# The first two chunks of three projections done in two sweeps, in one step of a hybrid decoder trunk

## Chip, cores and metric

The kernel runs on one NeuronCore of a Trainium2 chip (trn2). The time is the device time of one execution in microseconds (us), and smaller is better. TensorE is called PE in the profile, VectorE DVE, ScalarE ACT, GpSimd POOL, and SP is the queue that issues most transfers.

## The reference, cut to what matters

One inference step of a small trunk of two layers, for 256 prompt tokens and 32 sample tokens (8 sequences of 4) together: T = 288 columns. Layer 0 mixes tokens with gated linear attention (GLA), layer 1 with a recurrent block (RG-LRU), and behind each mixer stands a PEER block that picks experts by product keys. Each of these four sublayers begins with the same two steps, an RMS norm with a scale and a shift from the conditioning vector, and a projection of the normed activations by a dense weight matrix:

```python
hm = rms_norm(x, gain) * (1 + sc) + sh      # D_MODEL = 1024, x is tokens x 1024
gla:   q, k, v, g, lr = split(hm @ gla_w_in)     # 3072 columns, 24 chunks of 128, and 16 of lr
peer:  q = hm @ w_q[i]                           # 2048 columns, 16 chunks (wq0, wq1)
rg:    y_br, x_br = split(hm @ rg_w_in)          # 2560 columns, 20 chunks (rg_in)
```

The change concerns the projections `wq0` (PEER of layer 0), `rg_in` and `wq1` (PEER of layer 1).

## The kernel before, in words

Everything is float32, and a product is made more exact than one pass of PE by splitting both factors into a high part in PE's own format and the rest, the low part. Three products are made: high weight by high activation, high weight by low activation, low weight by high activation. The fourth, low by low, is left out. `three` (line 1213) issues these three matmuls for one block of 128 inputs, as lines 1216, 1217 and 1218, each 128x128 by 128x288.

**The weights.** A chunk is 128 output columns of the weight matrix, 128x1024 numbers, in which the eight blocks of 128 inputs (`KD` = 8, index `kk`) lie side by side. SP loads chunks into the ring `raw` of four slots. ACT makes the high part of chunk c (`high`, line 790, traced as L793, `w_hi<-raw`), DVE subtracts to get the low part (`low`, L1771, `w_lo<-raw,w_hi`). Both `w_hi` and `w_lo` have two slots, so chunk c+2 can be made only when PE has finished chunk c: ACT waits for `split_used`, which PE raises with the last matmul of a chunk, then copies chunk c out of PSUM (L804, in `rg_in` L1140) and only then makes the high part of chunk c+2. DVE waits for `hi_done` and raises `lo_done`, for which PE waits before chunk c+2.

**The norm.** PE sums squares (L1229), ACT takes the root, DVE refines it (L1793 to L1795). Then, block by block, DVE scales (L1809), ACT adds the shift and rounds to the high activations `hid_hi` (L856, raises `hh_ready`), and DVE subtracts to get `hid_lo` (L1813, raises `hl_ready`). The 32 sample columns are done by POOL for all blocks at once; ACT rounds them (L854, also `hh_ready`), POOL subtracts (L599, raises `smp_low`). DVE scales two blocks ahead of its subtraction.

**What PE does beside it.** Behind the squares PE does `gap_sums` (L1247): 64 matmuls for one sixth of a layer's conditioning product, two such groups before `wq0` and `rg_in`, one before `wq1`. Their sums are turned afterwards in halves: ACT copies a half into `ada_row` (`gap_half`, L767), PE transposes it (`ada_turn`, L1255) between two chunks, and only when a half has been transposed does ACT copy the next. DVE adds a bias (`gap_mods`). In the kernel before, the first transposes stand behind chunks 0, 1, 2 and 3 (`wq1`: 0 and 1).

**The order on PE before.** For a projection behind a norm PE waits for `smp_low`, then goes chunk by chunk. In chunk 0 it waits before block kk for `hl_ready` of that block:

```python
for kk in range(KD):
    if first and s == 0 and norm is not None:
        pe.wait_ge(hl_ready, LOW_BEFORE[name] + kk + 1)
    last = three(pu[:, s, 0:T], slice(kk * P, kk * P + P), kk, hid_hi[:, kk, :], hid_lo[:, kk, :], s, KD)
last.then_inc(split_used, 1)
```

`project` (line 1284) does this for `wq0` and `wq1`, with the rest of the chunks in a hardware loop of four chunks a turn; `rg_chunk` (line 1677) for `rg_in`, all 20 chunks in straight code, in the order of `RG_PLAN`. PSUM tile `pu` has four banks; chunk c uses bank c mod 4. ACT's side is `project` (line 795) with its `group`, and `rg_step` (line 1142); both are left as they are. There the order on ACT for c = 2, 3, 4 is: copy chunk c-2 out, high part of chunk c, `gap_half`. In `rg_in` DVE also does a convolution of one finished chunk (`conv_tile`, L2286 and L2290) behind each `low`.

Of the kernel before, what the change touches and what calls it, by code (L numbers as in the profile page):

```python
# [24 lines left out]
P = 128  # L25
D = 1024
KD = D // P
SEQ = 256
NB, NT = 8, 4
T = SEQ + NB * NT  # L30
# [87 lines left out]
STREAM, SPLIT, LOWS, BANKED, RAW = {}, {}, {}, {}, {}  # L118
# [27 lines left out]
def build_step(nc, xt, ct, par, con, ada, gla_in, w_lr, w_gate2, gla_out, wq, keys, u_tab, u_rows, v_tab, rg_in, gates,  # L146
               rg_out, rg_tail, gla_state, h_state, conv_state,
               y_out, gla_p_out, gla_s_out, h_out, conv_p_out, conv_s_out):
    with ExitStack() as ctx:
# [3 lines left out]
        def sem(name):  # L153
            return ctx.enter_context(nc.semaphore(name))
# [3 lines left out]
        hid_hi, hid_lo = hid_split[:, 0:KD, :], hid_split[:, KD:2 * KD, :]  # L158
        raw = sb("raw", [P, RING, D])
        w_hi = sb("w_hi", [P, 2, D], F32R)  # L160
        w_lo = sb("w_lo", [P, 2, D], F32R)
# [127 lines left out]
        pu = ctx.enter_context(nc.psum_tensor("pu", [P, 4, 512], F32))  # L289
# [19 lines left out]
        def gap_turned(g):  # L309

            return pm[:, GAP_BANK[g], 2 * P:4 * P]
# [12 lines left out]
        lo_done = sem("lo_done")  # L324
        split_used = sem("split_used")
        raw_used = sem("raw_used")
        gate_used = sem("gate_used")
        pu_evac = sem("pu_evac")
# [6 lines left out]
        smp_low = sem("smp_low")  # L335
# [49 lines left out]
        LOW_BEFORE = {"gla_in": 0, "gla_out": KD, "wq0": 2 * KD, "rg_in": 3 * KD, "rg_out": 4 * KD, "wq1": 5 * KD}  # L385
        HIGH_BEFORE = {"gla_in": 0, "gla_out": KD + 1, "wq0": 2 * KD + 2, "rg_in": 3 * KD + 3, "rg_out": 4 * KD + 4,
                       "wq1": 5 * KD + 4}
# [11 lines left out]
        counts = {name: c for name, c, _ in SEGMENTS}  # L399
# [810 lines left out]
        def _(pe):  # L1210
            mm = pe.matmul

            def three(out, cols, kk, r_hi, r_lo, s, n_k, stop=True):
                s2 = s % 2

                mm(out, w_hi[:, s2, cols], r_hi, start=(kk == 0), stop=False)  # L1216
                mm(out, w_hi[:, s2, cols], r_lo, start=False, stop=False)  # L1217
                return mm(out, w_lo[:, s2, cols], r_hi, start=False, stop=(stop and kk == n_k - 1))  # L1218

            def chunk(out, s2):  # L1220

                for kk in range(KD):
                    last = three(out, slice(kk * P, kk * P + P), kk, hid_hi[:, kk, :], hid_lo[:, kk, :], s2, KD)
                return last
# [27 lines left out]
            def ada_turn(g, half, turned):  # L1252

                pe.wait_ge(ada_row_ready, 2 * g + half + 1)
                pe.transpose(turned[:, half * P:half * P + P], ada_row[:], ident).then_inc(ada_tr, 1)  # L1255
# [25 lines left out]
                pe.wait_ge(hrep_done, 1)  # L1281
                gap_sums(UV_ADA)

            def project(name, norm=None, gaps=()):
                l0, u0 = LOWS[name], BANKED[name]
                if norm is None:
                    pe.wait_ge(hh_ready, HIGH_BEFORE[name] + 1)
                    pe.wait_ge(hl_ready, LOW_BEFORE[name] + 1)
                else:
                    pe.wait_ge(smp_low, norm + 1)  # L1290

                def group(i, first):
                    for s in range(4):
                        pe.wait_ge(lo_done, i * 4 + (l0 + s + 1))
                        if not first or u0 + s >= 4:
                            pe.wait_ge(pu_evac, i * 4 + (u0 + s - 3))
                        for kk in range(KD):
                            if first and s == 0 and norm is not None:
                                pe.wait_ge(hl_ready, LOW_BEFORE[name] + kk + 1)
                            last = three(pu[:, s, 0:T], slice(kk * P, kk * P + P), kk, hid_hi[:, kk, :], hid_lo[:, kk, :], s, KD)  # L1300
                        last.then_inc(split_used, 1)
                        if first and s < 2 * len(gaps):
                            ada_turn(gaps[s // 2], s % 2, gap_turned(gaps[s // 2]))

                group(0, True)
                with pe.Fori(1, counts[name] // 4) as i:
                    group(i, False)

            def peer(lay):
                gaps = (11,) if lay else (5, 6)  # L1310
# [310 lines left out]
            for j in range(24):  # L1621
# [11 lines left out]
                for kk in range(KD):  # L1633
                    if j == 0:
                        pe.wait_ge(hl_ready, kk + 1)
                    last = three(pu[:, j % 2, 0:T], slice(kk * P, kk * P + P), kk, hid_hi[:, kk, :], hid_lo[:, kk, :], j, KD)
# [35 lines left out]
            pe.wait_ge(mod_ready, 8)  # L1672
            for g in (8, 9):
                gap_sums(g)
            pe.wait_ge(smp_low, 3)

            def rg_chunk(c):

                pe.wait_ge(lo_done, LOWS["rg_in"] + c + 1)
                pe.wait_ge(pu_evac, BANKED["rg_in"] + c - 3)  # L1680
                for kk in range(KD):
                    if c == 0:
                        pe.wait_ge(hl_ready, LOW_BEFORE["rg_in"] + kk + 1)
                    last = three(pu[:, c % 4, 0:T], slice(kk * P, kk * P + P), kk, hid_hi[:, kk, :], hid_lo[:, kk, :], c, KD)
                last.then_inc(split_used, 1)

            def rg_gate(gate):

# [16 lines left out]

            for kind, c in RG_PLAN:
                if kind == "w":
                    rg_chunk(c)
                    if c < 4:
                        ada_turn(8 + c // 2, c % 2, gap_turned(8 + c // 2))  # L1710
                else:
                    if c == 0:
                        pe.wait_ge(mod_ready, 10)
                    rg_gate(c)
# [754 lines left out]
```

## Time and profile before

| | us |
|---|---|
| median of 3 runs | 2045.02 |
| lowest and highest of them | 2042.82 and 2045.97 |
| the profiled execution, as timed | 2046.68 |
| its span in the trace | 2044.9 |
| PE busy in it | 1998.0 (98%) |
| DVE, ACT, POOL busy | 1400.1, 1244.8, 833.8 |
| granted PE clock, mean | 0.993 of full |

The span is counted from the first to the last instruction. All times inside the trace below are us from the span's start. A timeline row has: start, duration, engine, line, operation, what it writes and reads, shapes, count, and in brackets the idle time of the engine just before it and what ended it. Matmuls overlap in the pipe, so the pace of PE is the distance between starts, not the duration.

### The profile page before, as it was taken

What the parts mean: (1) busy time and instruction counts of PE and PEld (TensorE: products, weight loads), DVE (VectorE), ACT (ScalarE), POOL (GpSimd) and SP (SyncE); (2) the same over time, 40 slices, a digit from 0 to 9 for tenths busy, and PEclk for the clock granted to TensorE, in tenths of its full rate; (3) what the DMA queues carried; (4) which work ended last, traced back from release to release, by engine and by line L of the source; (5) the groups of instructions that cost most, each with busy time, mean ns of one, the idle gap of its engine ahead of it and who ended that gap; (6) DMA issues with size and microseconds to landing.
All of it is one profiled execution on the core that took longest, in us unless ns stands there. A gap on an engine that the chain in (4) does not pass through costs nothing.

```text
span 2044.9 us, 41062 instructions
## 1 busy us (share of the span) xinstructions
PE 1998.0 (98%) x14242; PEld 1773.0 (87%) x14242; DVE 1400.1 (68%) x2782; ACT 1244.8 (61%) x2184; POOL 833.8 (41%) x452
## 2 busy tenths in 40 slices
PE   7999999999999999999999999999999999999998
PEld 4778899999999877777778889999999997777776
DVE  3436569955666687778776754997566667877785
ACT  3544445556777677677654634555677777767774
POOL 0010027884777422233212400888577752222330
PEclk8999999999999999999999999999999999999999
DMA  8856755665555689999947554566655558888883
GB/s 314 285 197 246 282 175 163 186 190 194 158 159 154 187 296 312 353 313 325 331 149 248 165 189 145 164 185 191 201 155 159 158 163 300 294 303 291 304 291 113
DMA packets 125466, 459.55 MB, mean 225 GB/s; under 512 B 14016, under 2 KB 14544, under 8 KB 124352
## 3 DMA queue, kind: packets, MB, share of 16 engines
q1 hardware_dynamic: 102976, 377.14, 57.2%
q0 software_dynamic: 21504, 79.53, 10.7%
q10 hardware_dynamic: 896, 1.76, 0.2%
q8 instruction: 47, 0.77, 0.2%
q14 instruction: 43, 0.35, 0.0%
HBM read 449.93 MB, written 8.44 MB: 224 GB/s over the span
## 4 chain that ended last, share of the span: by engine, by line
PE 90%; DVE 4%; DMA 4%; ACT 1%; issue 1%; SPq 0%; POOL 0%; DVEq 0%; ACTq 0%
PE pu L1360 12%; PE pu L1355 12%; PE pm L1431 12%; PE pm L1433 12%; PE pm L1432 12%; PE pu L1356 11%; PE pu L1216 4%; PE pu L1218 3%; PE pu L1217 3%; PE pm L1390 3%; DMA arena<-in_ada 1%; PE pm L1701 1%; DVE w_lo L1771 1%; DMA raw<-in_gla_in 1%; DMA raw<-in_gla_out 1%; PE pm L1324 1%
## 5 line engine op out<-in xcount | busy, mean ns | idle before, releaser
L793 ACT ACTIVATE w_hi<-raw 128x1024 fp32r<-128x1024 f32 x600 | 633.2, 1055 | 425.5 <-PE pm L1433 220.6
L1771 DVE TENSOR_TENSOR w_lo<-raw,w_hi 128x1024 fp32r<-128x1024 f32 x372 | 457.5, 1230 | 376.3 <-ACT w_hi L793 365.7
L1355 PE MATMUL pu<-hid_split,w_hi 128*128 128x256 f32 x2048 | 492.3, 281 | 1.3 <-ACT w_hi L793 1.3
L1356 PE MATMUL pu<-hid_split,w_hi 128*128 128x256 f32 x2048 | 491.1, 279 | 0.0
L1431 PE MATMUL pm<-w_hi,hid_split 128*128 128x512 f32 x1024 | 404.0, 394 | 2.6 <-DVE hid_split L2060 2.6
L1433 PE MATMUL pm<-w_lo,hid_split 128*128 128x512 f32 x1024 | 402.7, 393 | 0.0
L1432 PE MATMUL pm<-w_hi,hid_split 128*128 128x512 f32 x1024 | 401.7, 392 | 0.0
L1355 PEld LDWEIGHTS pu<-hid_split,w_hi 128*128 128x128 f32 x2048 | 385.9, 188 | 2.4 <-ACT w_hi L793 1.5
L1356 PEld LDWEIGHTS pu<-hid_split,w_hi 128*128 128x128 f32 x2048 | 385.1, 188 | 0.0
L643 POOL TENSOR_TENSOR w_lo<-raw,w_hi 128x1024 fp32r<-128x1024 f32 x128 | 306.1, 2391 | 153.2 <-ACT w_hi L793 153.2
L615 POOL TENSOR_TENSOR w_lo<-raw,w_hi 128x1024 fp32r<-128x1024 f32 x104 | 249.5, 2400 | 178.7 <-ACT w_hi L793 178.6
L1360 PE MATMUL pu<-hid_split,w_lo 128*128 128x256 f32 x2048 | 295.4, 287 | 0.3 <-POOL w_lo L615 0.3
L1360 PEld LDWEIGHTS pu<-hid_split,w_lo 128*128 128x128 f32 x2048 | 260.6, 189 | 0.5 <-POOL w_lo L615 0.5
L1431 PEld LDWEIGHTS pm<-w_hi,hid_split 128*128 128x128 f32 x1024 | 192.1, 188 | 70.4 <-issue 17.4
L1216 PE MATMUL pu<-hid_split,w_hi 128*128 128x288 f32 x736 | 227.8, 310 | 11.1 <-DVE w_lo L1771 3.4
L1433 PEld LDWEIGHTS pm<-w_lo,hid_split 128*128 128x128 f32 x1024 | 192.4, 188 | 44.1
L929 ACT ACTIVATE oh_w<-oh_eq,sel_w 128x128 f16<-128x128 f16 x512 | 163.9, 391 | 103.6 <-PE pm L1390 103.6
L1432 PEld LDWEIGHTS pm<-w_hi,hid_split 128*128 128x128 f32 x1024 | 192.7, 188 | 33.5
L1217 PE MATMUL pu<-hid_split,w_hi 128*128 128x288 f32 x736 | 219.5, 298 | 0.0
L1218 PE MATMUL pu<-hid_split,w_lo 128*128 128x288 f32 x736 | 218.8, 297 | 0.0
L630 POOL DMA_INDIRECT arena<-in_v_tab,coef x64 | 110.1, 1720 | 219.8 <-DVE arena L2086 174.6
L630 POOL DMA_INDIRECT arena<-in_u_rows,coef x64 | 76.4, 1194 | 237.2 <-ACT arena L980 235.7
(283 smaller groups left out, 2563.2 us busy)
## 6 DMA issues: line engine op xcount, KB each, us to landing
raw<-in_u_tab SPq DMA_DIRECT2D x256, 512.0 KB, 3.6
raw<-in_v_tab SPq DMA_DIRECT2D x256, 512.0 KB, 3.9
arena<-in_ada SPq DMA_DIRECT2D x56, 512.0 KB, 6.4
raw<-in_wq SPq DMA_DIRECT2D x32, 512.0 KB, 3.7
raw<-in_gla_in SPq DMA_DIRECT2D x24, 512.0 KB, 4.7
raw<-in_ada SPq DMA_DIRECT2D x24, 512.0 KB, 5.9
raw<-in_rg_in SPq DMA_DIRECT2D x20, 512.0 KB, 4.2
arena<-in_ada SPq DMA_DIRECT2D x8, 1024.0 KB, 16.8
```

Of the source, the lines that this page charges most:

```text
L643: pool.tensor_tensor(w_lo[:, c % 2, :], raw[:, slot, :], w_hi[:, c % 2, :].bitcast(F32), ALU.subtract).then_inc(lo_pool, 1)
L793: act.activation(w_hi[:, s2, :], raw[:, s4, :], ACT.Copy).then_inc(hi_done, 1)
L1216: mm(out, w_hi[:, s2, cols], r_hi, start=(kk == 0), stop=False)
L1217: mm(out, w_hi[:, s2, cols], r_lo, start=False, stop=False)
L1218: return mm(out, w_lo[:, s2, cols], r_hi, start=False, stop=(stop and kk == n_k - 1))
L1355: mm(pu[:, s, 0:SEQ], w_hi[:, s % 2, kk * P:kk * P + P], hid_hi[:, kk, 0:SEQ], start=(kk == 0), stop=False)
L1356: mm(pu[:, s, 0:SEQ], w_hi[:, s % 2, kk * P:kk * P + P], hid_lo[:, kk, 0:SEQ], start=False, stop=False)
L1360: last = mm(pu[:, s, 0:SEQ], w_lo[:, s2, kk * P:kk * P + P], hid_hi[:, kk, 0:SEQ], start=False, stop=(kk == KD - 1))
L1431: mm(out, hid_lo[:, s, tok], w_hi[:, s % 2, cols], start=start, stop=False)
L1432: mm(out, hid_lo[:, 4 + s, tok], w_hi[:, s % 2, cols], start=False, stop=False)
L1433: last = mm(out, hid_lo[:, s, tok], w_lo[:, s % 2, cols], start=False, stop=stop)
L1771: tt_(w_lo[:, s2 if l2 is None else l2, :], raw[:, s4, :], w_hi[:, s2, :].bitcast(F32), ALU.subtract).then_inc(lo_done, 1)
```

## The change

In `wq0`, `rg_in` and `wq1` the first two chunks are done together by a new function, `first_two`. Its first sweep goes over both chunks with the two products that need only the high activations (high weight and low weight), with PSUM sums left open in banks 0 and 1; before block kk of chunk 0 it waits for `hh_ready` of that block (a count that includes the sample columns). The second sweep adds the product with the low activations, eight matmuls a chunk, behind `smp_low` and `hl_ready`. Each chunk raises `split_used` with its last matmul of the second sweep. The transposes between chunks move by one chunk: they stand behind chunks 1, 2, 3 and 4 (`wq1`: 1 and 2). In `project` chunks 2 to 7 are written out straight, and the loop has two turns in place of three. The number of matmuls is unchanged.

```diff
--- before.py
+++ after.py
@@ -1281,30 +1281,47 @@
                 pe.wait_ge(hrep_done, 1)
                 gap_sums(UV_ADA)
 
-            def project(name, norm=None, gaps=()):
+            def first_two(name, norm):
+
+                l0, u0, n_high = LOWS[name], BANKED[name], HIGH_BEFORE[name]
+                for s in range(2):
+                    pe.wait_ge(lo_done, l0 + s + 1)
+                    pe.wait_ge(pu_evac, u0 + s - 3)
+                    for kk in range(KD):
+                        cols = slice(kk * P, kk * P + P)
+                        if s == 0:
+                            pe.wait_ge(hh_ready, n_high + kk + 2)
+                        mm(pu[:, s, 0:T], w_hi[:, s, cols], hid_hi[:, kk, :], start=(kk == 0), stop=False)
+                        mm(pu[:, s, 0:T], w_lo[:, s, cols], hid_hi[:, kk, :], start=False, stop=False)
+                pe.wait_ge(smp_low, norm + 1)
+                for s in range(2):
+                    for kk in range(KD):
+                        if s == 0:
+                            pe.wait_ge(hl_ready, LOW_BEFORE[name] + kk + 1)
+                        last = mm(pu[:, s, 0:T], w_hi[:, s, kk * P:kk * P + P], hid_lo[:, kk, :], start=False, stop=(kk == KD - 1))
+                    last.then_inc(split_used, 1)
+
+            def project(name, norm, gaps):
                 l0, u0 = LOWS[name], BANKED[name]
-                if norm is None:
-                    pe.wait_ge(hh_ready, HIGH_BEFORE[name] + 1)
-                    pe.wait_ge(hl_ready, LOW_BEFORE[name] + 1)
-                else:
-                    pe.wait_ge(smp_low, norm + 1)
-
-                def group(i, first):
+
+                def turn_gap(n):
+
+                    if 0 <= n < 2 * len(gaps):
+                        ada_turn(gaps[n // 2], n % 2, gap_turned(gaps[n // 2]))
+
+                def one(i, s):
+                    pe.wait_ge(lo_done, i * 4 + (l0 + s + 1))
+                    pe.wait_ge(pu_evac, i * 4 + (u0 + s - 3))
+                    chunk(pu[:, s, 0:T], s).then_inc(split_used, 1)
+
+                first_two(name, norm)
+                turn_gap(0)
+                for c in range(2, 8):
+                    one(c // 4, c % 4)
+                    turn_gap(c - 1)
+                with pe.Fori(2, counts[name] // 4) as i:
                     for s in range(4):
-                        pe.wait_ge(lo_done, i * 4 + (l0 + s + 1))
-                        if not first or u0 + s >= 4:
-                            pe.wait_ge(pu_evac, i * 4 + (u0 + s - 3))
-                        for kk in range(KD):
-                            if first and s == 0 and norm is not None:
-                                pe.wait_ge(hl_ready, LOW_BEFORE[name] + kk + 1)
-                            last = three(pu[:, s, 0:T], slice(kk * P, kk * P + P), kk, hid_hi[:, kk, :], hid_lo[:, kk, :], s, KD)
-                        last.then_inc(split_used, 1)
-                        if first and s < 2 * len(gaps):
-                            ada_turn(gaps[s // 2], s % 2, gap_turned(gaps[s // 2]))
-
-                group(0, True)
-                with pe.Fori(1, counts[name] // 4) as i:
-                    group(i, False)
+                        one(i, s)
 
             def peer(lay):
                 gaps = (11,) if lay else (5, 6)
@@ -1672,17 +1689,13 @@
             pe.wait_ge(mod_ready, 8)
             for g in (8, 9):
                 gap_sums(g)
-            pe.wait_ge(smp_low, 3)
+            first_two("rg_in", 2)
 
             def rg_chunk(c):
 
                 pe.wait_ge(lo_done, LOWS["rg_in"] + c + 1)
                 pe.wait_ge(pu_evac, BANKED["rg_in"] + c - 3)
-                for kk in range(KD):
-                    if c == 0:
-                        pe.wait_ge(hl_ready, LOW_BEFORE["rg_in"] + kk + 1)
-                    last = three(pu[:, c % 4, 0:T], slice(kk * P, kk * P + P), kk, hid_hi[:, kk, :], hid_lo[:, kk, :], c, KD)
-                last.then_inc(split_used, 1)
+                chunk(pu[:, c % 4, 0:T], c % 2).then_inc(split_used, 1)
 
             def rg_gate(gate):
 
@@ -1705,9 +1718,10 @@
 
             for kind, c in RG_PLAN:
                 if kind == "w":
-                    rg_chunk(c)
-                    if c < 4:
-                        ada_turn(8 + c // 2, c % 2, gap_turned(8 + c // 2))
+                    if c >= 2:
+                        rg_chunk(c)
+                    if 1 <= c < 5:
+                        ada_turn(8 + (c - 1) // 2, (c - 1) % 2, gap_turned(8 + (c - 1) // 2))
                 else:
                     if c == 0:
                         pe.wait_ge(mod_ready, 10)
```

## Rows read from the trace of the kernel before

**Rows 1.** The page: span, and chain that ended last by engine
```profile
span 2044.9 us, 41062 instructions
...
PE 90%; DVE 4%; DMA 4%; ACT 1%; issue 1%; SPq 0%; POOL 0%; DVEq 0%; ACTq 0%
```

**Rows 2.** Timeline of PE around the start of wq0
```profile
224.72 3.64 PE L1247 MATMUL pm<-arena,cond 128*9 128x256 f32 x64 [0.37 <-DMA arena<-in_ada]
228.29 0.40 PE L1216 MATMUL pu<-hid_split,w_hi 128*128 128x288 f32 x1
...
231.46 0.30 PE L1218 MATMUL pu<-hid_split,w_lo 128*128 128x288 f32 x1
...
231.62 0.38 PE L1216 MATMUL pu<-hid_split,w_hi 128*128 128x288 f32 x1
...
234.92 0.38 PE L1216 MATMUL pu<-hid_split,w_hi 128*128 128x288 f32 x1
```

**Rows 3.** Timeline of PE at the start of rg_in
```profile
1065.09 0.40 PE L1216 MATMUL pu<-hid_split,w_hi 128*128 128x288 f32 x1
...
1069.18 0.38 PE L1216 MATMUL pu<-hid_split,w_hi 128*128 128x288 f32 x1
...
1072.47 0.38 PE L1216 MATMUL pu<-hid_split,w_hi 128*128 128x288 f32 x1
```

**Rows 4.** Timeline of PE around the start of wq1
```profile
1205.49 3.64 PE L1247 MATMUL pm<-arena,cond 128*9 128x256 f32 x64
1211.14 0.37 PE L1216 MATMUL pu<-hid_split,w_hi 128*128 128x288 f32 x1 [2.01 <-DVE hid_split L1813]
...
1214.62 0.44 PE L1217 MATMUL pu<-hid_split,w_hi 128*128 128x288 f32 x1
1214.86 0.44 PE L1218 MATMUL pu<-hid_split,w_lo 128*128 128x288 f32 x1
...
1220.16 0.38 PE L1216 MATMUL pu<-hid_split,w_hi 128*128 128x288 f32 x1
```

**Rows 5.** Timeline of PE: two other long waits, and the matmul behind the first
```profile
1106.96 0.40 PE L1216 MATMUL pu<-hid_split,w_hi 128*128 128x288 f32 x1 [1.72 <-DVE w_lo L1771]
1107.20 0.30 PE L1217 MATMUL pu<-hid_split,w_hi 128*128 128x288 f32 x1
...
1164.85 0.37 PE L1216 MATMUL pu<-hid_split,w_hi 128*128 128x288 f32 x1 [1.73 <-DVE hid_split L2357]
```

**Rows 6.** Timeline of ACT in wq0: last high activations, then its work behind chunk 0
```profile
229.81 0.51 ACT L856 ACTIVATE hid_split<-arena,mod 128x256 fp32r<-128x256 f32 x1 [0.28 <-DVE arena L1809]
...
231.79 0.41 ACT L804 ACTIVATE arena<-pu 128x288 f32<-128x288 f32 x1 [1.30 <-PE pu L1218]
232.10 1.05 ACT L793 ACTIVATE w_hi<-raw 128x1024 fp32r<-128x1024 f32 x1
233.05 0.27 ACT L767 ACTIVATE ada_row<-pm 128x128 f32<-128x128 f32 x1
```

**Rows 7.** Timeline of DVE in wq0: the low part of chunk 2
```profile
233.19 1.22 DVE L1771 TENSOR_TENSOR w_lo<-raw,w_hi 128x1024 fp32r<-128x1024 f32 x1 [2.22 <-ACT w_hi L793]
```

**Rows 8.** Timeline of ACT in rg_in: last high activations; chunk 6 copied out
```profile
1067.43 0.51 ACT L856 ACTIVATE hid_split<-arena,mod 128x256 fp32r<-128x256 f32 x1 [0.28 <-DVE arena L1809]
...
1088.94 0.41 ACT L1140 ACTIVATE arena<-pu 128x288 f32<-128x288 f32 x1 [1.84 <-PE pu L1218]
```

**Rows 9.** Timeline of ACT in wq1: high sample columns, last high activations
```profile
1209.48 0.42 ACT L854 ACTIVATE hid_split<-arena 128x256 fp32r<-128x256 f32 x1
...
1214.59 0.51 ACT L856 ACTIVATE hid_split<-arena,mod 128x256 fp32r<-128x256 f32 x1 [0.28 <-DVE arena L1809]
```

**Rows 10.** Timeline of DVE in rg_in: the low part of chunk 7
```profile
1087.30 1.23 DVE L1771 TENSOR_TENSOR w_lo<-raw,w_hi 128x1024 fp32r<-128x1024 f32 x1
```

**Rows 11.** Busy time by stretch in wq1: PE, PEld, DVE, ACT, POOL, clock, DMA, GB/s
```profile
1212.60:1216.10 3.50, 3.47 (x13) 3.20 (x14) 3.14 (x8) 1.81 (x5) 0.00 (x0) 0.53 0.57 231
```

**Rows 12.** Timeline of PE in GLA, just before a second stretch at half clock
```profile
166.03 1.99 PE L1512 MATMUL pm<-arena 64*128 64x256 f32 x8 [1.18 <-DVE arena L1849]
```

## The prediction

> **What bounds the kernel now.** I read the page first. PE is busy for 98% of the span and is 90% of the chain that ended last [rows 1], so time that PE gains or loses is the time of the kernel, unless a later wait swallows it. The profiled execution took 2046.68 us, 1.8 us more than its span, and stands 1.66 us above the median of 2045.02 us. The sums below are made on its trace and then put on the median. The question is what PE does around the first three chunks of each of the three projections, so I read the timeline of PE there, and then that of ACT and DVE beside it.
>
> In `wq0` PE is busy with the second `gap_sums` until about 228.3 us and goes into chunk 0 at 228.29 without an idle moment; chunk 0 and 1 then run without a wait, 228.29 to 231.62 and 231.62 to 234.92 [rows 2]. There the low activations are always there in time. In `rg_in` the start is covered in the same way, but chunk 0 takes from 1065.09 to 1069.18, 4.09 us against 3.33 us in `wq0` [rows 2, 3]: 0.76 us of waiting for `hid_lo`. In `wq1` there is only one `gap_sums`, which ends at 1209.13, and PE idles 2.01 us until 1211.14; chunks 0 and 1 then last until 1220.16, 9.02 us against 6.63 us [rows 2, 4]. So all that an earlier start can win is 0, 0.76 and about 4.4 us at the three places.
>
> **Units.** A matmul behind a wait takes 0.24 us to the next start [rows 5], and chunk 0 of `wq0` has 3.17 us from its first to its last start [rows 2]: (3.17 - 0.24) / 22 = 0.133 us a matmul. A chunk of 24 is 3.20 us; with a transpose 3.30 us [rows 2], so a transpose costs 0.10 us.
>
> **The price of the change: chunk 2 comes late.** `w_hi` and `w_lo` have two slots, and ACT makes the high part of chunk 2 only when chunk 0 is finished. In `wq0` the last matmul of chunk 0 starts at 231.46; ACT copies the chunk out from 231.79, rounds the weights from 232.10 [rows 6], and DVE subtracts from 233.19 to 234.41 [rows 7]. That is 2.95 us, with 0.06 us for the signal to PE 3.01 us (an estimate: the signal from ACT's end at 233.15 to DVE's start takes 0.04 us). Before, all of chunk 1 lay over it: PE needed chunk 2 3.46 us after that last start (234.92 - 231.46), with 0.45 us to spare. Now chunk 0 is finished in the second sweep, and only the eight low products of chunk 1 are left to cover it, 8 x 0.133 = 1.06 us, and one transpose. PE must wait 3.01 - 0.13 - 1.06 - 0.10 = 1.72 us before chunk 2, at each of the three places. It is the same ACT and DVE work; it has lost its cover.
>
> **wq0.** The start stays at 228.29. The first sweep has 32 matmuls, so its last one starts at 228.29 + 0.24 + 30 x 0.133 = 232.52, and the eighth of the second sweep at 233.58. The last high activations are begun at 229.81 and done 0.51 us later [rows 6], while the sweep needs them at 232.1: no wait. Chunk 2 is ready at 233.58 + 3.01 = 236.59, against 234.92 before: 1.67 us later. The first matmul behind a wait costs about 0.03 us more than one behind a transpose (an estimate, from 0.24 us and from the 0.10 us of a transpose), and one transpose more is still to come, since they all move by one chunk: 0.10 us. Sum: **1.80 us lost**.
>
> **rg_in.** From 1065.09 the same arithmetic gives the eighth matmul of the second sweep at 1070.38, since the last high activations are done at 1067.94 [rows 8] and the sweep wants them at 1068.9. Chunk 2 is ready at 1073.39, against 1072.47 [rows 3]: 0.92 us later, with the 0.13 us **1.05 us lost**. The 0.76 us of waits are won, and the wait before chunk 2 takes them and more. Further on DVE is near its limit, as it has a convolution beside each chunk: the low part of chunk 7 begins at 1087.30 and ends at 1088.53 [rows 10], and PE begins chunk 7 at about 1088.75: ACT copies chunk 6 out at 1088.94 [rows 8], and in `wq0` the copy begins 0.17 us behind the next chunk (231.79, 231.62) [rows 2, 6]. That margin of 0.2 us moves as a whole, since both ends hang on chunk 2 and on the transposes; I cost it at nothing. If it went, its whole size would be some 0.2 us.
>
> **wq1.** The first sweep can begin when the high sample columns are there, 1209.48 + 0.42 = 1209.90 [rows 9], some 1.2 us earlier than before. But the sweep's 32 matmuls are only 4.4 us of work and the last high activations, made in turn with DVE's low ones, come 5.2 us later, so the sweep is paced by the norm. The last block is there at 1214.59 + 0.51 = 1215.10 [rows 9]; with 0.06 us for the signal, four matmuls of it (0.64 us) and seven more of the second sweep (0.93 us) the last matmul of chunk 0 starts at 1216.73. Chunk 2 is ready at 1219.74 against 1220.16 [rows 4]; with the 0.13 us **0.29 us won**. Of the 2.0 us that the two sweeps win here, 1.7 us go into the wait before chunk 2.
>
> **What else moves.** Nothing is added to SP or POOL, and their waits on PE's counts come later in the program. ACT's `gap_half` for the halves behind chunks 3 and 4 now finds its transpose only after the chunk that stands before it in PE's order, so it runs ahead of the copy, 0.27 us [rows 6] and about 0.1 us of waiting. Preparation of the next chunk then takes 3.3 to 3.4 us from the last start, and PE needs it after 3.46 us: hidden by a bare 0.1 us. If that cover is gone, it is 0.1 to 0.2 us in each of at most two chunks a projection. The longer straight code I cost at nothing: `rg_in` has all its chunks in straight code and runs at the same 3.30 us a chunk (1069.18 to 1072.47) as `wq0` [rows 2, 3]. For a loop turn less the trace shows no price; I bound it by 0.1 us either way.
>
> **Sum.** 1.80 + 1.05 - 0.29 = 2.56 us slower, 2049.2 us on the profiled execution and **2047.6 us** on the median: 0.13%. What a measurement of this kernel can tell from no change is 0.2%, or 4.1 us, so the forecast is no change, on the slow side.
>
> **Rival 1, slower: the new waits let PE's clock fall.** PE ran at half clock in a stretch of `wq1`: matmuls start 0.24 us apart (1214.62, 1214.86) [rows 4], and the granted clock is 0.53 over 3.5 us [rows 11], which is 1.2 GHz for some 3.3 us. Before it PE had idled 2.01 us, and was waiting block by block. Another fall followed a wait of only 1.18 us with thin matmuls (64 rows) around it [rows 12]. Against it: waits of 1.72 and 1.73 us went by at full clock [rows 5]. The new waits are 1.7 us each, so they stand just at this limit. In 3.3 us at half clock PE makes 14 matmuls, which at full clock take 1.8 us: 1.5 us lost for each fall. One fall makes 2049.1 us, just at the bound of 0.2%, two 2050.6, three 2052.1. It decides where an idle stretch of 1.7 us counts as 2.01 us did and not as 1.72 us did. For `wq1` it also cuts the other way: the idle 2.01 us is broken up, and the old fall may vanish (its cost is in the 2.39 us of rows 4 already and is counted as won).
> The Trainium skill speaks against this change here: TensorE: Matmul & The Clock Gate, section "A second HAM failure mode: psum-queue depth-cycling", says that short idle moments between groups of matmuls, coming often enough, make the clock swing between its two levels. By that, more of these waits would end in a fall; the trace has two waits of 1.7 us that did not.
>
> **Rival 2, a gain: the wait before chunk 2 costs nothing**, because PE's earlier start leaves room or a later wait swallows it. Then 1.72 us less are lost at each place: `wq0` loses 0.08 us, `rg_in` wins 0.67 us and `wq1` 2.01 us, 2.6 us in all, 2042.4 us. For it speaks only that PE has one wait of 1.72 us for DVE later in `rg_in` [rows 5]; against it, that DVE's chain there starts from the same chunks, and that no wait follows in `wq0` and `wq1` before the next long stretch of dense matmuls.
>
> **Rival 3: the sweeps begin no earlier anywhere**, since the high activations of a block wait for something else. Then `rg_in` stays as reckoned and `wq1` loses 1.2 us more: 3.8 us, 2048.8 us.
>
> **How the numbers follow.** Forecast 0.55, rival 1 0.27, rival 2 0.10, rival 3 0.08. Slower by over 0.2%: half of a single fall, all of two or three, and some of rival 3, 0.27 in all. Faster by over 0.2% needs rival 2 and more than it gives, 0.04. The same: 0.69. The range goes from 2043.5 (part of rival 2) to 2051.0 (two falls); the spread of the runs before, 2042.8 to 2046.0, is of that order.
>
> **What would show it.** In the new trace PE stands idle 1.6 to 1.8 us, ended by DVE's L1771, before chunk 2 of each of the three projections. In `rg_in` and `wq1` no wait for `hid_lo` of chunk 0 is left, in `wq1` PE begins at about 1209.96 and shows short gaps ended by ACT's L856. From the first high product to chunk 2 it should be 8.3 us in `wq0` and `rg_in`, and 9.8 us in `wq1`. A wait of under 0.5 us before chunk 2 would make the forecast wrong; so would a granted clock under 1 behind it.

## The result, and the profile after

The changed kernel takes **2052.8 us**, the median of six runs (2049.13 to 2055.85), against 2044.97 us for six runs of the kernel before (2042.82 to 2045.97). The ratio is 1.0037, with a 95% interval of 1.0027 to 1.0047: slower by 0.37%, or 7.8 us. The forecast was 2047.6 us, within 0.2% of no change, and the range ended at 2051.0 us. The side was right, the size was three times too small.

The profiled execution took 2053.72 us. Its page: span, busy time, and the chain that ended last.

```profile
span 2051.7 us, 41050 instructions
...
PE 2003.7 (98%) x14242; PEld 1777.7 (87%) x14242; DVE 1400.5 (68%) x2782; ACT 1243.9 (61%) x2184; POOL 834.0 (41%) x452
...
PE 91%; DVE 4%; DMA 2%; ACT 2%; issue 1%; SPq 0%; POOL 0%; DVEq 0%; ACTq 0%
```

Little of the loss can be read here. PE is still 98% busy and makes up nine tenths of the chain, as in [rows 1]. Its busy time is 5.7 us more with the same 14242 matmuls, but the page doesn't say where. The list of waits of PE tells more (what was waited for: us in total, times, longest):

```profile
PE pu L1216 <- DVE w_lo L1785: 9.1, 8, 1.7
...
PE pu L1294 <- ACT hid_split L856: 2.0, 6, 0.7
```

Of the 9.1 us, 4.6 are the three new waits before chunk 2. The second line is new: short waits inside the first sweep. The timeline of PE in `wq0` has both (start, duration, line, tiles, count, idle time before and what ended it):

```profile
228.31 0.40 PE L1294 MATMUL pu<-hid_split,w_hi 128*128 128x288 f32 x1
...
230.19 0.29 PE L1295 MATMUL pu<-hid_split,w_lo 128*128 128x288 f32 x1
230.74 0.40 PE L1294 MATMUL pu<-hid_split,w_hi 128*128 128x288 f32 x1 [0.26 <-ACT hid_split L856]
...
233.27 2.27 PE L1301 MATMUL pu<-hid_split,w_hi 128*128 128x288 f32 x16
235.38 0.27 PE L1255 MATMUL pm<-const,ada_row 128*128 128x128 f32 x1
237.19 0.40 PE L1216 MATMUL pu<-hid_split,w_hi 128*128 128x288 f32 x1 [1.53 <-DVE w_lo L1785]
```

Chunk 2 begins 8.88 us behind the first product. The wait before it is the forecast one: from the transpose's start to chunk 2 there are 1.81 us. PE is idle for 1.53 of them, a little under the 1.6 to 1.8 us that the prediction gave as the sign, because the transpose itself takes the first 0.27 us. The gap at 230.74 was not forecast. It stands before the eighth and last block of chunk 0, whose high activations ACT begins at 230.18 and has ready at 230.69. ACT's timeline shows that, and then the work behind chunk 0; DVE's shows the low part of chunk 2:

```profile
230.18 0.51 ACT L856 ACTIVATE hid_split<-arena,mod 128x256 fp32r<-128x256 f32 x1 [0.28 <-DVE arena L1823]
...
234.52 0.41 ACT L804 ACTIVATE arena<-pu 128x288 f32<-128x288 f32 x1 [3.67 <-PE pu L1301]
234.82 1.05 ACT L793 ACTIVATE w_hi<-raw 128x1024 fp32r<-128x1024 f32 x1
```
```profile
235.91 1.23 DVE L1785 TENSOR_TENSOR w_lo<-raw,w_hi 128x1024 fp32r<-128x1024 f32 x1 [4.58 <-ACT w_hi L793]
```

This is the chain of [rows 6, 7], with the same durations: copy, round, subtract, and PE goes on 0.05 us later, at 237.19. In `rg_in` the sweep is held up twice:

```profile
1067.41 0.40 PE L1294 MATMUL pu<-hid_split,w_hi 128*128 128x288 f32 x1
...
1069.52 0.40 PE L1294 MATMUL pu<-hid_split,w_hi 128*128 128x288 f32 x1 [0.24 <-ACT hid_split L856]
...
1070.31 0.40 PE L1294 MATMUL pu<-hid_split,w_hi 128*128 128x288 f32 x1 [0.26 <-ACT hid_split L856]
...
1072.84 2.27 PE L1301 MATMUL pu<-hid_split,w_hi 128*128 128x288 f32 x16
...
1076.76 0.40 PE L1216 MATMUL pu<-hid_split,w_hi 128*128 128x288 f32 x1 [1.53 <-DVE w_lo L1785]
```

And in `wq1`, where the norm sets the pace from the start:

```profile
1214.53 0.37 PE L1294 MATMUL pu<-hid_split,w_hi 128*128 128x288 f32 x1 [0.91 <-ACT hid_split L854]
...
1216.48 0.40 PE L1294 MATMUL pu<-hid_split,w_hi 128*128 128x288 f32 x1 [0.71 <-ACT hid_split L856]
...
1218.07 0.47 PE L1294 MATMUL pu<-hid_split,w_hi 128*128 128x288 f32 x1 [0.26 <-ACT hid_split L856]
...
1219.65 0.61 PE L1294 MATMUL pu<-hid_split,w_hi 128*128 128x288 f32 x1
1220.05 0.45 PE L1295 MATMUL pu<-hid_split,w_lo 128*128 128x288 f32 x1
1220.29 0.45 PE L1294 MATMUL pu<-hid_split,w_hi 128*128 128x288 f32 x1
...
1223.04 2.29 PE L1301 MATMUL pu<-hid_split,w_hi 128*128 128x288 f32 x16
...
1226.98 0.40 PE L1216 MATMUL pu<-hid_split,w_hi 128*128 128x288 f32 x1 [1.53 <-DVE w_lo L1785]
```

The last block of chunk 0 starts at 1219.65. Only then, from 1220.29 to 1223.04, do the sixteen high products of chunk 1 come, and all of them need activations that have long been there. A third thing shows: from 1218.07 the matmuls are longer. The busy time by stretch (columns as in [rows 11]; the ninth figure, behind POOL's, is the granted clock):

```profile
1218.20:1221.70 3.50, 3.42 (x12) 2.79 (x13) 2.04 (x6) 1.18 (x3) 0.00 (x0) 0.51 0.28 110
1221.70:1225.00 3.30, 3.30 (x26) 3.30 (x26) 0.00 (x0) 0.69 (x2) 0.00 (x0) 1.00 0.00 0
```

PE runs at 1.2 GHz for 3.4 us and at 2.4 GHz again behind it. The kernel before had such a stretch in [rows 11], a little earlier in its work.

The changed kernel shows one more stretch at half clock behind `wq0`, which has nothing to do with the changed code. It stands in the output projection of the recurrent block (`rg_out`), between `rg_in` and `wq1`, behind the old wait that ends at 1164.85 in [rows 5] and at 1169.33 here. The same fifteen matmuls ran at full clock in the first trace of before:

```profile
1170.50:1173.80 3.30, 3.27 (x15) 3.02 (x13) 3.30 (x8) 0.88 (x3) 0.00 (x0) 0.50 0.97 379
```
```profile
1166.00:1169.30 3.30, 2.36 (x15) 1.75 (x13) 3.30 (x8) 0.89 (x3) 0.00 (x0) 1.00 0.96 349
```

This fall costs nothing: a wait of 0.79 us for DVE that the kernel before has at 1169.21 is gone here, and from the gates behind `rg_in` to the last square sum before `wq1` both take 94.3 us.

**Where the 7.8 us are.** I measured three stretches in every trace: from the first matmul of `wq0` to the key scores, from that of `rg_in` to its gates, and from the last square sum of the norm to the end of `wq1`. All other stretches behind `wq0` agree within 0.3 us with the first trace of before; the part ahead of it, whose code is the same in all kernels, ends between 225.0 and 230.0 us. So the stretches tell apart what the medians can't, and the two need not agree: between two kernels they differ by up to 2 us below. In us, with the difference to the first trace of before:

| kernel | wq0 | rg_in | wq1 | us at half clock in wq1 |
|---|---|---|---|---|
| before | 51.69 | 45.80 | 59.88 | 3.4 |
| e0_before (same kernel) | 51.69 | 45.81 | 59.34 (-0.54) | none |
| after | 54.07 (+2.37) | 47.95 (+2.15) | 62.34 (+2.46) | 3.4 |
| e1_interleaved | 53.46 (+1.77) | 47.01 (+1.21) | 59.55 (-0.33) | none |
| e2_third_slot | 51.68 (-0.01) | 46.14 (+0.34) | 61.84 (+1.96) | 6.8 |
| e3_third_interleaved | 51.66 (-0.04) | 45.08 (-0.72) | 57.72 (-2.16) | none |
| e4_filled | 53.51 (+1.81) | 47.95 (+2.15) | 63.08 (+3.20) | 6.8 |
| e5_one_chunk | 52.48 (+0.78) | 46.15 (+0.35) | 61.98 (+2.11) | 6.8 |
| e6_high_first | 53.43 (+1.74) | 47.67 (+1.87) | 63.14 (+3.27) | 6.8 |
| e7_third_slot_old_order | 51.69 (0.00) | 46.04 (+0.24) | 59.34 (-0.54) | none |
| e8_sweep_filled | 54.28 (+2.59) | 47.96 (+2.16) | 61.72 (+1.85) | none |
| e9_third_again | 51.66 (-0.04) | 45.24 (-0.56) | 57.75 (-2.12) | none |

`wq0` is not the same in every trace of the changed order. after, e4, e6 and e8 have one and the same first sweep there. In after and e8 PE idles 0.26 us before the last block; in e4 and e6 it shows no idle time there, since the last high activations are ready 1.7 and 2.1 us behind the first product instead of 2.4 and 2.6.

### The profile page after: what moved, and what is told of

The parts are those of the page before. It is cut to its first block, busy times and chain, and to the rows that moved or that the text cites. A ratio compares the mean times of both kernels' runs of the same rounds, so it can differ in the third digit from the quotient of the medians.

```text
span 2051.7 us, 41050 instructions
## 1 busy us (share of the span) xinstructions
PE 2003.7 (98%) x14242; PEld 1777.7 (87%) x14242; DVE 1400.5 (68%) x2782; ACT 1243.9 (61%) x2184; POOL 834.0 (41%) x452
## 4 chain that ended last, share of the span: by engine, by line
PE 91%; DVE 4%; DMA 2%; ACT 2%; issue 1%; SPq 0%; POOL 0%; DVEq 0%; ACTq 0%
PE pu L1377 12%; PE pu L1372 12%; PE pm L1448 12%; PE pm L1450 12%; PE pm L1449 11%; PE pu L1373 11%; PE pu L1216 4%; PE pu L1218 4%; PE pu L1217 4%; PE pm L1407 3%; PE pm L1714 1%; DVE w_lo L1785 1%; DMA arena<-in_ada 1%; PE pm L1341 1%; PE pm L1229 1%; DVE arena L2304 1%
## 5 line engine op out<-in xcount | busy, mean ns | idle before, releaser
L1216 PE MATMUL pu<-hid_split,w_hi 128*128 128x288 f32 x688 | 214.0, 311 | 13.4 <-DVE w_lo L1785 9.1
L1217 PE MATMUL pu<-hid_split,w_hi 128*128 128x288 f32 x688 | 206.6, 300 | 0.0
L1218 PE MATMUL pu<-hid_split,w_lo 128*128 128x288 f32 x688 | 206.0, 299 | 0.0
```

## The experiments

**Theory A**, formed on this trace: the loss is three waits before chunk 2 (5 us), chunk 1's high products coming behind the norm instead of inside it (3 us), and one stretch at half clock (1 us). **Theory B**: the new waits themselves bring the clock down, and that is most of it. In the diffs below, "-" is the changed kernel.

**e1_interleaved** lets the first sweep go block by block over both chunks, as the prediction had read it. The number of products and of waits for ACT stays.

```
-for s in range(2):
-    pe.wait_ge(lo_done, l0 + s + 1)
-    pe.wait_ge(pu_evac, u0 + s - 3)
-    for kk in range(KD):
-        if s == 0:
-            pe.wait_ge(hh_ready, n_high + kk + 2)
+pe.wait_ge(lo_done, l0 + 2)
+pe.wait_ge(pu_evac, u0 - 2)
+for kk in range(KD):
+    pe.wait_ge(hh_ready, n_high + kk + 2)
+    for s in range(2):
         (high weights, low weights) of chunk s, block kk
```

> The first sweep goes block by block over both chunks, four matmuls a block, instead of 16 of chunk 0 and then 16 of chunk 1. Theory A (three parts: about 1.7 us of wait before chunk 2 at each of three places, 5 us; chunk 1's high products come only behind the norm's last block, 0.55 + 0.5 + 1.6 us; the rest the clock): 2.7 us less than the changed kernel, about 2050 us, with the wait before chunk 2 still 1.5 us of idle time. Theory B (most of the loss is PE's clock falling in the new waits): no clear gain, about 2052.5 us.

Measured: 2047.26 us (2045.95 to 2050.43, 11 runs), before beside it 2045.41 us, ratio 1.0008 (0.9999 to 1.0017). Of the 7.8 us above before, 1.85 are left. The gain of 6.0 us is more than twice the 2.7 us expected; the stretches put 4.3 us of it on the three places (6.98 less 2.65), and the rest is not explained. The timeline of PE in its `wq1`:

```profile
1214.12 0.37 PE L1293 MATMUL pu<-hid_split,w_hi 128*128 128x288 f32 x1 [0.90 <-ACT hid_split L854]
...
1219.25 0.40 PE L1293 MATMUL pu<-hid_split,w_hi 128*128 128x288 f32 x1
...
1219.88 2.24 PE L1300 MATMUL pu<-hid_split,w_hi 128*128 128x288 f32 x16
1221.96 0.27 PE L1255 MATMUL pm<-const,ada_row 128*128 128x128 f32 x1
1223.79 0.40 PE L1216 MATMUL pu<-hid_split,w_hi 128*128 128x288 f32 x1 [1.55 <-DVE w_lo L1784]
```

Behind the last block (1219.25) the second sweep begins after 0.63 us instead of 3.39. The sixteen products of chunk 1 have filled the gaps between blocks, and in `wq1` the half clock is gone with the gaps (e1 keeps the fall in `rg_out`, at 1170.25). The three waits before chunk 2 are all still there, 1.53, 1.54 and 1.55 us idle, and none of them brought the clock down in the dense work behind it. That speaks against theory B.

**e2_third_slot** keeps the changed order and gives the weights of chunk 2 a place of their own. The place holds half a chunk, 2 KB a partition: ACT rounds blocks 0 to 3 of chunk 2 into it right behind the norm, DVE makes their low part in `w_lo` once the first sweep has used chunk 0's low weights, and the other half follows when chunk 0 is finished.

```
+w_third = sb("w_third", [P, D // 2], F32R)
+# ACT, behind the norm
+act.activation(w_third[:], raw[:, s4, 0:HALF_D], ACT.Copy).then_inc(third_hi, 1)
+# DVE
+dve.wait_ge(lows_used, NTH[name])
+tt_(w_lo[:, 0, 0:HALF_D], raw[:, s4, 0:HALF_D], w_third[:].bitcast(F32), ALU.subtract).then_inc(third_lo, 1)
+# PE, chunk 2
+high_w = w_third[:, cols] if kk < 4 else w_hi[:, 0, cols]
```

> The changed kernel with room for half of the high part of chunk 2 in a third place, made before chunk 0 is finished, so that chunk 2 need not wait. Theory A: the three waits of 1.7 us vanish and nothing else, about 5 us less than the changed kernel, 2047.8 us; the order of the first sweep still costs its 2.7 us. Theory B: the gain is larger than 5 us only if the clock falls vanish with the waits; if the wait was not on the path, no gain.

Measured: 2046.58 us (2044.52 to 2051.01, 11 runs), ratio 1.0008 (0.9999 to 1.0016). The first two lines are PE at chunk 2 of `wq0`, the third is the stretch at half clock in `wq1`:

```profile
232.55 0.27 PE L1288 MATMUL pm<-const,ada_row 128*128 128x128 f32 x1
232.57 0.38 PE L1241 MATMUL pu<-hid_split,w_third 128*128 128x288 f32 x1
```
```profile
1211.20:1218.00 6.80, 6.54 (x25) 5.92 (x25) 3.17 (x8) 1.95 (x5) 0.00 (x0) 0.50 0.21 81
```

The waits before chunk 2 are gone and with them 6.2 us of the median. A gain over 5 us had been named as a sign of theory B, if the falls of the clock went with the waits. They did not: in `wq1` PE ran at half clock for 6.8 us here, twice as long as in the changed kernel. The stretches give 4.7 us (6.98 less 2.29): 1.81 in `rg_in`, 2.38 in `wq0`, where the last block was in time in this trace, and 0.50 in `wq1`, where the longer half clock takes back the rest.

**e3_third_interleaved** is both edits together.

> Both: first sweep block by block, and the third place for chunk 2. Theory A: wq0 as before (+0.1 us), rg_in 0.7 us and wq1 2.0 us better than the kernel before, 2042.4 us, faster than both. If the early start is worth nothing: 2045 us.

Measured: **2042.57 us** (2037.94 to 2048.25, 12 runs), ratio 0.9989 (0.9980 to 0.9997). PE's timeline at chunk 2 of `wq0`, and from the first product of `wq1`:

```profile
229.39 2.27 PE L1335 MATMUL pu<-hid_split,w_hi 128*128 128x288 f32 x16
231.50 0.27 PE L1288 MATMUL pm<-const,ada_row 128*128 128x128 f32 x1
231.53 0.38 PE L1241 MATMUL pu<-hid_split,w_third 128*128 128x288 f32 x1
...
1206.02 0.37 PE L1326 MATMUL pu<-hid_split,w_hi 128*128 128x288 f32 x1 [0.91 <-ACT hid_split L870]
...
1211.77 2.24 PE L1335 MATMUL pu<-hid_split,w_hi 128*128 128x288 f32 x16
```

Chunk 2 stands right behind the transpose, without idle time. Against e1 the three stretches lose 1.81, 1.93 and 1.83 us: that is what one wait before chunk 2 costs, where the prediction had 1.72.

**e4_filled** covers the wait with work: ten matmuls without use stand behind chunk 1's transpose in all three projections. They add computation whose result nobody reads.

```
+pe.wait_ge(pu_evac, u0)
+for n in range(10):
+    mm(pu[:, 3, 0:T], hid_hi[:, 0, 0:P], hid_hi[:, 1, :], start=True, stop=True)
```

> The changed kernel with ten idle matmuls (1.33 us, into a free bank) put into the wait before chunk 2, so that PE is busy there without doing anything. Theory A: the wait stays as it is and only clock falls behind it go, 1 us at most: 2051.5 to 2053 us. Theory B: 4 us or more come back, 2048.5 us, and the granted clock is 0.995 in most runs.

Measured: 2053.7 us (2050.57 to 2056.47, 5 runs), ratio 1.0046 (1.0033 to 1.0059), as slow as the changed kernel within the spread and a little above what either theory gave. PE in `wq1` before chunk 2, and the clock over the sweep:

```profile
1222.16 1.58 PE L1321 MATMUL pu<-hid_split 128*128 128x288 f32 x10
1223.96 0.40 PE L1216 MATMUL pu<-hid_split,w_hi 128*128 128x288 f32 x1 [0.22 <-DVE w_lo L1792]
```
```profile
1212.80:1219.60 6.80, 6.78 (x23) 5.56 (x24) 3.68 (x10) 2.20 (x5) 0.00 (x0) 0.50 0.38 154
```

PE idles 0.22 us where it idled 1.53, and nothing is won at the three waits. (`wq0` is 0.56 us shorter than in the changed kernel, because the last block of its sweep was in time in this trace.) The half clock stands in the first sweep of `wq1`, ahead of the filled place. Theory B falls: the new waits cost time of their own and not the clock.

**e0_before** is the kernel before once more, for a second trace.

> The kernel before once more, for a second trace of it. All theories: 2043 to 2047 us; from the first matmul of a projection to the end of it 51.7 us in wq0 and 45.8 us in rg_in as in the first trace. What is asked is whether PE's clock falls at the start of wq1 here too.

Measured: 2046.86 us (one run, so without an interval). `wq0` and `rg_in` agree to 0.01 us with the first trace. `wq1` takes 59.34 instead of 59.88 us, since PE never fell to half clock there:

```profile
1211.93 0.37 PE L1216 MATMUL pu<-hid_split,w_hi 128*128 128x288 f32 x1 [2.00 <-DVE hid_split L1813]
```

The wait of 2.00 us is the one of [rows 4] and stands at its full length, yet the clock held. The fall that rival 1 was built on is not brought about by that wait alone.

**e5_one_chunk** does chunk 0 alone in two sweeps and chunk 1 in full behind it, so that all of chunk 1 covers the preparation of chunk 2.

```
-(two sweeps over s in range(2))
+(high products of chunk 0; low products of chunk 0).then_inc(split_used, 1)
+pe.wait_ge(lo_done, l0 + 2)
+pe.wait_ge(pu_evac, u0 - 2)
+chunk(pu[:, 1, 0:T], 1).then_inc(split_used, 1)
```

> Only chunk 0 is done in two sweeps (16 matmuls with high, 8 with low activations), and chunk 1 in full behind it, so that chunk 1 covers the preparation of chunk 2 again. Theory A: no wait before chunk 2; wq0 0.5 us slower than before as the sweep overtakes the norm, rg_in 0.3 us slower, wq1 0.2 us faster: 2046 us, 7 us less than the changed kernel. If the loss came from two sweeps as such (open sums, other order of products) or from the straight code: it stays near 2052 us.

Measured: 2047.63 us (2044.39 to 2050.89, 11 runs), before beside it 2045.32 us, ratio 1.0009 (0.9999 to 1.0019). The cover is back, as PE's timeline in `wq0` shows:

```profile
228.41 0.40 PE L1292 MATMUL pu<-hid_split,w_hi 128*128 128x288 f32 x1 [0.27 <-ACT hid_split L856]
228.65 0.30 PE L1293 MATMUL pu<-hid_split,w_lo 128*128 128x288 f32 x1
228.79 1.23 PE L1297 MATMUL pu<-hid_split,w_hi 128*128 128x288 f32 x8
...
233.07 0.38 PE L1216 MATMUL pu<-hid_split,w_hi 128*128 128x288 f32 x1
```

No wait before chunk 2, but the last block of the sweep is late as before. The median is 1.6 us above what I expected. In its trace `wq1` alone took 2.3 us more than expected; it ran 6.8 us at half clock, and I had counted on none.

**e6_high_first** swaps two instructions on ACT: chunk 2's weights are rounded before chunk 0 is copied out.

```
 if c == 2:
     act.wait_ge(split_used, m_rg + 1)
-    rg_evac(c - 2)
     high(at, 0, full)
+    rg_evac(c - 2)
```

> The changed kernel, but ACT makes the high part of chunk 2 first and copies chunk 0 out after it. Theory A: the wait before chunk 2 is the chain ACT copy, ACT round, DVE subtract, so it shortens by the 0.3 us that the copy takes before the rounding, 1.5 to 1.2 us of idle time at each place, 0.9 us in all. If the wait hangs on something else (the bank, the transpose), it stays 1.5 us.

Measured: 2053.22 us (2050.97 to 2055.24, 6 runs), ratio 1.0033 (1.0021 to 1.0045). ACT and PE in `wq0`:

```profile
235.76 1.06 ACT L793 ACTIVATE w_hi<-raw 128x1024 fp32r<-128x1024 f32 x1 [3.63 <-PE pu L1308]
236.73 0.39 ACT L806 ACTIVATE arena<-pu 128x288 f32<-128x288 f32 x1
```
```profile
238.13 0.40 PE L1223 MATMUL pu<-hid_split,w_hi 128*128 128x288 f32 x1 [1.24 <-DVE w_lo L1792]
```

The idle time falls from 1.53 to 1.24, 1.24 and 1.26 us: the copy was on the chain with the 0.3 us that it takes ACT from one start to the next. The 0.9 us that this should give don't show in the median, which neither confirms nor denies them; in this trace `wq1` ran 6.8 us at half clock.

**e7_third_slot_old_order** has the third place of e2, but takes chunks 0 and 1 as the kernel before does, three products a block.

> The third place for chunk 2 with the order of products of the kernel before (each chunk in full). Theory A: chunk 2 did not wait there, so the place alone gains nothing: 2045 us, and the 2.9 us of the interleaved version need both parts. If the third place itself was the gain: 2042.5 us.

Measured: 2046.99 us (2045.01 to 2048.07, 11 runs), ratio 1.0004 (0.9995 to 1.0013). The place alone is worth nothing, since in the old order the preparation of chunk 2 was covered (0.45 us to spare, by the working on [rows 2, 6, 7]). This kernel also keeps the straight code and the moved transposes: its `wq0` and `wq1` are those of e0_before to 0.01 us, and its `rg_in` is 0.2 us longer.

**e8_sweep_filled** tests what brings the clock down. In `wq1` alone, two matmuls without use are added to each of the eight blocks of chunk 0's sweep, so that a block has four, as in e1. Everything else is the changed kernel.

```
+if s == 0 and norm == 3:
+    if kk == 0:
+        pe.wait_ge(pu_evac, u0)
+    for n in range(2):
+        mm(pu[:, 3, 0:T], hid_hi[:, 0, 0:P], hid_hi[:, 0, :], start=True, stop=True)
```

> The changed kernel; in wq1 alone the sweep over chunk 0 gets two idle matmuls a block into a free bank, so that PE has four matmuls in each 0.79 us between two blocks of the norm, as in the interleaved version, but does no useful work with them. If the half clock in wq1 comes from the thin sweep (two matmuls a block: five traces of five with a fall, none of two with four a block), the fall is gone, and wq1 from the last square to its end takes 61.5 us in place of 62.3. If it comes from the waits, the order of products or the phase of the run, the fall is still there and the stretch takes 62.3 us or more.

Measured: 2051.7 us (2051.28 to 2054.86, 5 runs), before beside it 2044.89 us, ratio 1.0039 (1.0025 to 1.0052). The busy time over the sweep, and chunk 2:

```profile
1216.00:1219.40 3.40, 3.40 (x20) 2.71 (x21) 2.94 (x8) 1.69 (x4) 0.00 (x0) 1.00 0.57 227
```
```profile
1225.06 0.40 PE L1216 MATMUL pu<-hid_split,w_hi 128*128 128x288 f32 x1 [1.53 <-DVE w_lo L1790]
```

With sixteen matmuls more, `wq1` is 0.62 us shorter (61.72 against 62.34, expected 61.5), and PE stays at 2.4 GHz. The medians don't show so little: 1.0039 here and 1.0037 for the changed kernel. The wait of 1.53 us before chunk 2 is unchanged.

**e9_third_again** is e3 once more.

> The interleaved version with the third place once more, on whatever chip it falls: 0.9986 of the kernel before, between 0.998 and 0.9995, and no fall of the clock in wq1.

Measured: 2044.33 us (2040.04 to 2046.25, 11 runs), ratio 0.9992 (0.9983 to 1.0001). The stretches repeat those of e3 within 0.16 us: 2.7 us less than the first trace of before, 2.2 us less than e0_before, which had no fall. That is 0.1% of the time, half of what a measurement of this kernel can tell from no change. The version e3 leaves out nothing of the computation and is ahead in both series, but only one of the two intervals excludes 1. The gain rests on the stretches.

## Why the prediction was wrong

**The step that failed** is the arrangement of the first sweep. In the working for `wq1` the prediction counts, behind the last high activations, "four matmuls of it (0.64 us) and seven more of the second sweep", and for the other two places it takes the last block to be wanted only after nearly the whole sweep of 32 matmuls. The diff has `for s` outside and `kk` inside, and only `s == 0` waits for the activations. So all of chunk 0 comes first, its last block is wanted after 14 matmuls, and chunk 1's sixteen follow. The code that I took for granted is e1, and e1 measures the prediction's own sum:

| | wq0 | rg_in | wq1 | sum |
|---|---|---|---|---|
| prediction | +1.80 | +1.05 | -0.29 | +2.56 |
| e1, against the first trace of before | +1.77 | +1.21 | -0.33 | +2.65 |
| after, against the same | +2.37 | +2.15 | +2.46 | +6.98 |

From the first product to chunk 2, e1 takes 8.26 us (229.57 to 237.83), 8.27 us (1067.96 to 1076.23) and 9.67 us (1214.12 to 1223.79). The prediction had 8.3, 8.3 and 9.8. The changed kernel takes 8.88, 9.35 and 12.45 us.

**What the true order costs**, place by place, after less e1. In `wq0` 0.60 us in this trace: the sweep wants the last block 0.24 + 13 x 0.133 = 1.97 us behind its first product (units of the prediction), and it is there after 2.38 (230.69 - 228.31). In e4, where it is there after 1.72, the same order costs nothing: `wq0` takes 53.51 us, 0.05 more than in e1. In `rg_in` 0.94 us: two starts come 0.53 and 0.55 us behind the matmul before them instead of 0.13 (1068.99 to 1069.52, 1069.76 to 1070.31), and each is followed by 0.24 instead of 0.13: 2 x 0.41 + 2 x 0.11 = 1.04 us. In `wq1` 2.79 us. Sixteen products of chunk 1 come behind the norm, 2.13 us at full clock, instead of between its blocks, where the last block's two for chunk 1 (0.27 us) stand in either order: 1.86 us. The rest is the clock.

**The clock** costs about 0.9 us in `wq1`: from 1219.65 the last two matmuls of chunk 0 and all of chunk 1 take 3.39 us to 1223.04, where 0.37 + 2.13 = 2.50 us would do. The sum against a trace of before with no fall there is 2.37 + 2.14 + 3.00 = 7.5 us, and the medians say 7.8. The first trace of before had a fall of its own, worth 0.5 us, in the place where I took my base.

**The wait before chunk 2** was forecast with the right cause and nearly the right size: 1.72 us, and 1.81 to 1.93 us when e3 takes it away. It is at all three places, ended by the low part of the weights, as the prediction said (as line 1785 now). That `hid_lo` is no longer waited for in `rg_in` and `wq1` was right as well; the waits for the high part that took their place in `rg_in` were not seen.

**The costs set to nothing** held. Straight code and the moved transposes bring no loss: in e1 the three stretches come out within 0.16 us of a sum that has no term for them, and e7, which has both, shows none in `wq0` and `wq1`. The 0.16 us in `rg_in` lie further on: PE's last two waits there for low weights are 0.11 and 1.72 us in the changed kernel, but 0.74 and 1.24 us in e1 and much the same in e7 and e9. e3 and e9 are one kernel and show one pair each, so this goes with the execution and not with the edit.

**Rival 1** had the wrong place and too high a price. It ended slower, like the result, and its 2052.1 us for three falls is near the measured number, but by accident: its mechanism was that the new waits bring the clock down. e1 has all three waits at full length without a fall behind them, and e4 takes their idle time away without a gain. The fall in the changed stretches lies ahead of the wait in `wq1`, in the sweep. It gave 1.5 us as the price of a fall, for matmuls that stand back to back; the falls measured cost 0.9 us (after), 0.5 us (before) and nothing (`rg_out`), since there PE is partly waiting anyway. And its argument against itself was weaker than it looked: of the two long waits of [rows 5], the one of 1.72 us (1.24 to 1.26 us in e1, e7 and e9) went by at full clock in all twelve traces, but behind the one of 1.73 us, in `rg_out`, the clock fell in seven of the twelve. The Trainium skill's page TensorE: Matmul & The Clock Gate, section "A second HAM failure mode: psum-queue depth-cycling", which the prediction weighed, speaks of short idle moments between groups of matmuls that come often. The trace agrees with it, if it is applied to the sweep of `wq1` (waits of 0.71, 0.26 and 0.26 us before three pairs in a row) and not to the single new waits of 1.5 us.

**Rival 2** fell, since the wait costs its full length. **Rival 3** fell: in e1 `wq1` gains what the earlier start was to give.

**The range** missed by 1.8 us. It was built from waits and falls around a sweep whose order had been taken as certain. A rival for another order of the 32 products was missing.

What stays open: whether a full third place would do better than half of one, and whether filling the sweeps of `wq0` and `rg_in` would change anything; neither was tried. The medians put the changed kernel 1.7 and 2.0 us further above e1 and e2 than the stretches do, and no run explains that.

## What to carry to other kernels

When work is moved ahead to hide a producer, write down the new order instruction by instruction and ask of each product which input it needs and which of the others could stand in the gaps: here sixteen products that needed nothing new were put behind the sweep that waits for the norm instead of between its blocks, at 4.3 us over the three places, 2.8 of them in `wq1`. When two buffers take turns, finishing both at nearly the same time takes away the cover under which the next one is made: 3.0 us of copy, rounding and subtraction had 1.1 us of matmuls over it. The cure took both edits, a place for half of the next weights and a sweep by blocks; each alone was no better than the kernel before.

## What the hardware showed that I had not expected

In `wq1` the clock fell where the norm's pace spread the matmuls thinly. A block comes every 0.79 us (1216.48, 1217.27, 1218.07). With two matmuls a block it fell to 1.2 GHz in all five kernels that have that order (after, e2, e4, e5, e6), for 3.4 us or 6.8 us. With four a block, useful ones (e1, e3, e9) or not (e8), it stayed at 2.4 GHz in all four. With three, in the old order, it fell in one trace of three (before; not in e0 and e7). So more matmuls made the stretch faster, by 0.62 us for sixteen that nobody reads. These are single traces of each kernel, and after and e8 are the only pair that differs in nothing else; that the added matmuls keep the clock up is likely by nine traces, and not shown by repeats of one kernel.

The clock also fell in `rg_out`, for 3.4 us, in seven traces of twelve (e0_before, after, e1, e2, e5, e7, e8), without cost. There a wait of 1.7 us is followed by groups of three matmuls with gaps between them. Which of the two brings the fall was not tested, and the same code went by at full clock in the other five.

A wait of 1.53 us with dense matmuls on both sides left the clock alone in every trace that had it at `wq0` and `rg_in`. The price of such a wait is more than its idle time. In `wq0` 1.81 us pass from the start of the transpose before it to chunk 2 (235.38 to 237.19), where e3 has 0.03 (231.50 to 231.53), and the first matmul behind the wait has 0.24 us to the next start instead of 0.13 (237.19 to 237.43): 1.9 us, and e3 gives back 1.81 to 1.93.
